# Strassen's seven products in the first SwiGLU of a hybrid encoder block on 8 cores

## What was changed

In nine of the eleven pairs of tiles (pairs 2 to 10, tiles 4 to 21; `PLAIN = 2`) gate and up projection of both tiles are one product of 2 x 2 blocks (two tiles by two halves of the 1024 features, against two halves of features by two halves of tokens), and it is made by Strassen's method in Winograd's form: seven products of blocks in place of eight. A block product is 4 x 3 matmuls of 264 columns that all add into one bank. They are called `a{j}.{n}` for the gate of pair j and `b{j}.{n}` for its up projection, n = 1 to 7.

What this needs: (1) The input has 1/rms multiplied in once (`normed`) and lies as seven blocks `xo`, four of them sums, each as hi and lo. So gates and silus need no scaling in these pairs. (2) For each pair and projection VectorE makes the three weight sums and the difference of 128 x 512 (`sum_weights`), and two pieces plus one block of 1536 columns are split. (3) The seven results are put together from PSUM by ScalarE (`copy_p1`) and VectorE (`take_first`, `take_u3`, `take_mid`, `take_last`), one after the other; `hid` is made in two parts (tokens low of one tile with high of the other, then the rest), and so are `hid_hi` and `hid_lo`. `hid_lo` is made by VectorE, no longer by POOL. (4) The down projection of a pair adds both tiles in PSUM, so VectorE adds 8 times per pair in place of 16. (5) There is one set of `hid_hi` and `hid_lo`: `hid_hi` of a pair waits for the last down of the pair before. (6) POOL's addition to the bias of the neighbourhood attention waits for the second add of the ninth pair's down tiles, which is made while TensorE works on the tenth pair; before it ran after the last tile of FFN1.

The operands take room: FFN1 has a ring of 11 slots in place of 26; eleven other places open only after the last up product `b10.3`, and three after the last down `d10.7`. The table has 42 slots in place of 44. Counted off it, 112 of the 192 loads are let go ahead of `ga`; nine of them wait for `b10.3`, five for `d10.7`.

```diff
+DUOS = FC // 2
+PLAIN = 2
+PRODUCT = {1: ("A11", "B11"), 2: ("A12", "B21"), 3: ("S4", "B22"), 4: ("A22", "T4"), 5: ("S1", "T1"),
+           6: ("S2", "T2"), 7: ("S3", "T3")}
...
+FIRST_UNITS = ("d0 d1 d2 d3 d4 d5 a1 d6 a2 a6 d7 a7 a5 a4 a3 b1 b2 b6 b7 b5 b4 b3").split()
+UNITS = ("a1 a2 a6 d0 a7 d1 a5 d2 a4 d3 a3 b1 d4 b2 b6 d5 b7 b5 d6 b4 d7 b3").split()
...
+        RING = 11
+        take(RING * 4 * PIECE)
...
-        RING = (nc.sbuf_usable_end - place[0]) // (4 * PIECE)
-        ring_at = take(RING * 4 * PIECE)
...
-                (early_at, 2 * 4 * PIECE, None, "lat1"),
-                (early_at + 2 * 4 * PIECE, 4 * PIECE, None, "nv"),
-                (h_own_at, 8 * SPLIT, None, "q"),
-                (na_PT_at, 8 * PAIRS * P, None, "uv2"),
-                (sq_sum_at, 3 * TILE, "uk0", None),
+                (early_at, 2 * 4 * PIECE, last_up, "lat1"),
+                (early_at + 2 * 4 * PIECE, 4 * PIECE, last_up, "nv"),
+                (x_hi_at + DK * TILE, x_lo_at - x_hi_at - DK * TILE, last_up, None),
+                (h_own_at, 8 * PIECE, last_up, "q"),
+                (down_hi_at, 8 * PIECE, last_down, None),
+                (na_PT_at, 8 * PAIRS * P, last_down, "uv2"),
...
+            def down(j, m):
+                begin(f"d{j}.{m}")
...
+                    if after in ("a", "b"):
+                        pe.wait_ge(last_sums, product(j + (after == "a"), after) + 1)
+                    else:
+                        pe.wait_ge(h_added, DK * j + after)
+                if m == 0:
+                    pe.wait_ge(hid_split, 2 * (j + 1))
+                    split_done(pe, f"d{2 * j + 1}")
+                for i in range(2):
+                    for n, (hi, right) in enumerate(((True, hid_hi), (True, hid_lo), (False, hid_hi))):
+                        w = weight(f"d{2 * j + i}", m)[0 if hi else 1]
+                        for a in range(2):
+                            mm = nc.tensor.matmul(banks(b)[:, a, :], w, right[:, 2 * i + a, :],
+                                                  start=i == 0 and n == 0, stop=i == 1 and n == 2)
...
+            def multiply(j, x, n):
...
+                elif n == 6:
+                    split_done(pe, f"{x}{j}.S")
+                elif n == 7:
+                    pe.wait_ge(p1_copied, q + 1)
+                elif n in (5, 4):
+                    pe.wait_ge(first_sums, q + 1)
+                elif n == 3:
+                    pe.wait_ge(mid_sums, q + 1)
+                if j == PLAIN and x == "a":
+                    pe.wait_ge(xo_split, X_ORDER.index(X_PLACE[right]) + 1)
+                b = BANK_OF[x][n]
+                for k in range(KH):
+                    at_ = X_PLACE[right]
+                    mm = three_products(ps[:, b, 0:HALF], operand(x, j, left, k), (xo_hi[:, at_, k, :], xo_lo[:, at_, k, :]),
+                                        k == 0, k == KH - 1)
...
+            def hidden_hi(j, late):
+
+                act.wait_ge(hid_ready, hid_count(j, late))
+                if j and not late:
+                    job(act, f"d{j - 1}.7")
...
+            def sum_weights(j, x):
...
+                tt(w_sum[x][:, 0, :], p1[:, 0:half], p1[:, half:], add).then_inc(ev("s1_s2"), 1)
+                tt(p1[:, 0:half], p0[:, 0:half], p1[:, 0:half], sub).then_inc(sums_done, 1)
+                eng.wait_ge(ev("s1_s2"), 2 * q + 1)
+                tt(w_sum[x][:, 1, :], w_sum[x][:, 0, :], p0[:, 0:half], sub).then_inc(ev("s1_s2"), 1)
+                eng.wait_ge(ev("s1_s2"), 2 * q + 2)
+                tt(w_sum[x][:, 2, :], p0[:, half:], w_sum[x][:, 1, :], sub).then_inc(sums_done, 1)
...
+            def take_first(j, x):
...
+                tt(to[:, 0:7:6, :], sums(x, (2, 6)), to[:, 4:5, :].broadcast_to([P, 2, HALF]), add).then_inc(first_sums, 1)
...
+                tt(to[:, 5, :], sums(x, (7,))[:, 0, :], to[:, 6, :], add).then_inc(u3_sums, 1)
...
+                tt(to[:, 3:5, :], sums(x, (5,)).broadcast_to([P, 2, HALF]), to[:, 5:7, :], add).then_inc(mid_sums, 1)
...
+                tt(to[:, 1:3, :], sums(x, (3, 4)), to[:, 4:6, :], add).then_inc(last_sums, 1)
...
-                gp.wait_ge(hid_hi_done, i + 1)
-                hi, lo = hid_parts[i == FC - 1]
-                nc.gpsimd.tensor_tensor(lo[:], hid[:], hi[:], ALU.subtract).then_inc(hid_split, 1)
...
+            gp.wait_ge(h_added, DK * (DUOS - 3) + 2)
```

More of the change, by code:

```diff
@@ L201, in build @@
[L201 to L208 removed]
+        BLOCK = 4 * KH * HALF
+        xo_lo_at, xo_hi_at = take(7 * BLOCK), take(7 * BLOCK)
+        xo = at("xo", xo_lo_at, [P, 7, KH, HALF])
+        xo_lo = at("xo_lo", xo_lo_at, [P, 7, KH, HALF], F32R)
@@ L479, in key_arrived, with three_products @@
             eng.wait_ge(ev(f"{name}_split"), 1)
+        def three_products(dst, w, r, first, last):
+            for n, (x, y) in enumerate(((w[0], r[0]), (w[0], r[1]), (w[1], r[0]))):
+                mm = nc.tensor.matmul(dst, x, y, start=first and n == 0, stop=last and n == 2)
+            return mm
         def three_passes(dst, w, r, first, last):
@@ new lines, in last_downs, with quarters @@
+            def last_downs():
+                j = DUOS - 1
+                def quarters(m, late):
+                    p = LAST_DOWN_PAIRS[m]
+                    for i, a in ((0, 1), (1, 0)) if late else ((0, 0), (1, 1)):
+                        for n, (hi, right) in enumerate(((True, hid_hi), (True, hid_lo), (False, hid_hi))):
+                            mm = nc.tensor.matmul(pair(p)[:, a, :], weight(f"d{2 * j + i}", m)[0 if hi else 1],
+                                                  right[:, 2 * i + a, :], start=not late and n == 0, stop=late and n == 2)
+                    return mm
+                pe.wait_ge(hid_split, 2 * j + 1)
+                pe.wait_ge(u3_sums, 2 * (DUOS - PLAIN))
+                split_done(pe, f"d{2 * j + 1}")
+                for m in range(DK):
+                    if m < 3:
+                        pe.wait_ge(h_added, DK * j)
+                        quarters(m, False)
+                pe.wait_ge(hid_split, 2 * (j + 1))
+                for m in range(DK):
+                    begin(f"d{j}.{m}")
+                    if m >= 3:
+                        pe.wait_ge(h_added, DK * j + m - 2)
+                        quarters(m, False)
+                    end(quarters(m, True), JOB_STEPS[f"d{j}.{m}"])
```

616 lines of the change are left out of this document (462 added, 154 removed).

## The program it belongs to

```python
def rmsnorm(x, g):
    xf = x.astype(jnp.float32)
    y = xf * lax.rsqrt(jnp.mean(xf * xf, axis=-1, keepdims=True) + EPS)
    return (y * g.astype(jnp.float32)).astype(x.dtype)

def swiglu(x, w_gate, w_up, w_down):
    return (jax.nn.silu(x @ w_gate) * (x @ w_up)) @ w_down
...
    h = jnp.concatenate([meta, x], axis=1)
    h = h + 0.5 * swiglu(rmsnorm(h, ffn1_norm[l]), ffn1_w_gate[l], ffn1_w_up[l], ffn1_w_down[l])   # 1024 -> 2816 -> 1024
    xn = rmsnorm(h, mix_norm[l])
    proj = xn @ w_in[l]
    ...
    h = h + merged @ w_out[l]
    h = h + 0.5 * swiglu(rmsnorm(h, ffn2_norm[l]), ffn2_w_gate[l], ffn2_w_up[l], ffn2_w_down[l])
    return h[:, N_META:]
```

## Where the time went without the edit

| what | us |
|---|---|
| device time, median of 2 runs | 608.78 (608.43 to 609.12) |
| the profiled execution | 608.86 |
| its span, on the slowest core (core 5) | 607.1 |
| its span on cores 0 and 1 | 598.4 |
| PE busy | 596.4 (98%), 4295 matmuls |
| PE loading weights, beside the matmuls | 507.9 (84%) |
| VectorE (DVE) busy | 355.9 (59%), 400 instructions |
| ScalarE (ACT) busy | 172.0 (28%) |
| GpSimd (POOL) busy | 115.3 (19%) |

### One profiled run, no edit

The page is one execution under the profiler, slowest core; times in us unless marked ns, Lnnn a source line. Parts: engine busy times, 40 slices in busy tenths (PEclk is TensorE's granted clock), DMA queues, the critical chain, the costliest instruction groups (busy, mean ns, idle before and its releaser), DMA issues.

```text
span 607.1 us, 9953 instructions; the slowest of 8 cores (598.4 to 607.1 us)
## 1 busy us (share of the span) xinstructions
PE 596.4 (98%) x4295; PEld 507.9 (84%) x4295; DVE 355.9 (59%) x400; ACT 172.0 (28%) x251; POOL 115.3 (19%) x71
## 2 busy tenths in 40 slices
PE   6999999999999999999999999999999999999997
PEld 6999999999999999999999999978788637533342
DVE  4976667776666777666676776687557664110000
ACT  5432222122122222212222222257334525120000
POOL 3221222121122212112221220450742000000000
...
DMA packets 30924, 102.02 MB, mean 168 GB/s; under 512 B 3616, under 2 KB 5152, under 8 KB 30880
## 3 DMA queue, kind: packets, MB, share of 16 engines
...
q10 hardware_dynamic: 544, 0.54, 0.3%
...
## 4 chain that ended last, share of the span: by engine, by line
PE 92%; DMA 4%; DVE 3%; ACT 0%; SPq 0%; issue 0%; DVEq 0%
PE ps L485 65%; PE ps L605 13%; DMA slot<-weights 4%; PE ps L492 3%; PE ps L802 2%; PE ps L660 2%; PE ps L704 1%; DVE xg_lo L1378 1%; PE ps L773 1%; PE ps L650 1%; PE ps L794 1%; DVE slot_lo L451 1%; DVE x_lo L1259 1%; PE ps L781 0%; PE ps L892 0%; PE ps L718 0%
## 5 line engine op out<-in xcount | busy, mean ns | idle before, releaser
L485 PE MATMUL ps<-x_hi,w_hi 128*128 128x264 f32 x704 | 145.6, 288 | 4.5 <-DVE slot_lo L451 4.2
L485 PE MATMUL ps<-x_lo,w_hi 128*128 128x264 f32 x704 | 144.0, 286 | 0.0
L485 PE MATMUL ps<-x_hi,slot_lo 128*128 128x264 f32 x704 | 143.8, 286 | 0.0
L451 DVE TENSOR_TENSOR slot_lo<-slot,w_hi 128x1024 fp32r<-128x1024 f32 (+1 forms) x68 | 109.1, 1631 | 36.7 <-ACT w_hi L446 36.5
L1300 DVE SCALAR_TENSOR_TENSOR h<-ps,h 128x528 f32<-128x528 f32 x176 | 124.0, 707 | 4.5 <-DVE gate_n L1286 0.2
L485 PEld LDWEIGHTS ps<-x_hi,w_hi 128*128 128x128 f32 x704 | 110.2, 190 | 5.9 <-issue 4.7
L485 PEld LDWEIGHTS ps<-x_lo,w_hi 128*128 128x128 f32 x704 | 110.3, 190 | 0.0
L485 PEld LDWEIGHTS ps<-x_hi,slot_lo 128*128 128x128 f32 x704 | 110.2, 190 | 0.0
L446 ACT ACTIVATE w_hi<-slot 128x1024 fp32r<-128x1024 f32 (+1 forms) x68 | 69.4, 1025 | 76.2 <-PE ps L485 74.5
L1545 POOL TENSOR_TENSOR hid_lo<-hid,hid_hi 128x528 fp32r<-128x528 f32 x21 | 45.0, 2141 | 189.9 <-ACT hid_hi L1003 189.9
L485 PE MATMUL ps<-hid_hi,w_hi 128*128 128x264 f32 x336 | 69.3, 288 | 0.0
...
## 6 DMA issues: line engine op xcount, KB each, us to landing
...
```

Source lines behind the costliest of these rows:

```text
L451: nc.vector.tensor_tensor(lo_part(PIECES[c][0])[:, cols], slot(PIECES[c][0])[:, cols], w_hi[:, c % SPLITS, cols], ALU.subtract).then_inc(l ...
L485: mm = nc.tensor.matmul(dst[:, a, :], x, y[:, a * HALF:(a + 1) * HALF], start=first and n == 0, stop=last and n == 2)
```

## A guess before measuring

TensorE was taken to bound FFN1 and weight loads the tail; 608.9 - 26.4 (matmuls) + 6.4 (way in) + 6.6 (loads) = 595.5 us, in a range from 587 to 607.

## Measured

New time over old: 0.9749, so faster.

The changed kernel takes 593.77 us (median of 9 runs, 593.31 to 594.13) against 609.27 for the kernel before in the same runs; the ratio is 0.9749 with a 95% interval of 0.9739 to 0.9760. The forecast was 595.5 in a range from 587 to 607. The profiled execution took 593.94 us, its slowest core 592.1.

What follows compares the result with a forecast made beforehand.

Steps and rivals of the forecast that it cites:

- VectorE, 27.8 us a pair in the sum: Steady FFN1 pairs: VectorE's work summed to 27.8 us against TensorE's 32.2, so TensorE stays the bound with 4.4 to spare.
- The rival without overlap: VectorE's instructions do not overlap: 30.3 us a pair, the way in costs 10.2 in place of 6.4, 599 us; chance 0.15.
- the slower rival: VectorE bounds the nine pairs, a split costing 1.66 us: 37.0 us a pair, 43 more in all, 639 us; chance 0.05.
- The tightest chain: Steady pairs, from product b3's end to the pair's first down projection: 3.1 us, covered by 4.4 of the next pair's products.
- the small stalls: Rival: each pair stalls 0.5 to 1.3 us if the chain's spare is eaten, 600 to 607 us; chance 0.08.
- The way in: Five TensorE waits in FFN1, four entering the first seven-product pair and one at FFN1's end: together 6.4 us, upper end 10.2.
- (a): Start of d1.0: the second plain pair's hid_hi may be written only after d0.7, so TensorE idles 2.2 us.
- (b) to (e): TensorE waits before a3, b5 and b3 and at FFN1's end: 1.6, 0.8, 0.9 and 0.9 us.
- (b): Wait before a3 in the first seven-product pair: VectorE needs 24.3 us, TensorE is there after 22.7, so 1.6 us.
- The loads: Tail from ga on: 80 weight loads in place of 76 still to come, 6.6 us more; range 0 to 11.
- The clock of the mixer: Mixer: its granted clock, 0.99 then 0.81 on core 5, was let fall 20 us after FFN1's end, as before.
- The kinder tail: Rival: the clock falls at a time of the run, 591.7 us, or on no core, 587; chance 0.17.

Runs made afterwards that it cites:

- experiment 2: Changed kernel with product 1 of each pair and projection made twice, 216 matmuls more: 620.65 us, ratio 1.0169 to the kernel before.
- experiment 1: Kernel before with four slots fewer in its ring (17 in place of 21), nothing else changed: 617.63 us, ratio 1.0121.
- later groups: Experiments 5 to 12, variants of the changed kernel run on other chips beside the kernel before; the mixer took 71.5 us in place of 78.6.
- experiment 4: Changed kernel with ten more additions of 512 columns per pair on VectorE, from the third of the nine pairs on: 630.02 us, ratio 1.0322.

## Review

### Why the prediction held, and the step that missed

- **TensorE is the bound of FFN1, a matmul is worth its full 0.122 us.** Shown in both directions: 216 matmuls fewer in the change, 216 put back in experiment 2. A steady pair's matmuls came 0.1213 apart, not 0.1221.
- **VectorE, 27.8 us a pair in the sum.** 27.74 were measured in a whole pair. Splits of 1024 took 1.22 us as taken, and the weight sums at 102.32, 102.92 and 103.53 us start 0.60 to 0.61 apart while each lasts 0.68, as in the rows they were priced by. The Trainium skill (VectorE: DVE Perf Modes, "The DRAIN you can't avoid") has the next instruction start only when the pipe is empty, and adds that one which is not held starts earlier; these rows are the second case. The rival without overlap, at 30.3 a pair and 599, falls: with four more additions a pair would then have been at 33 and longer than TensorE's, and it was not. One reading of the prediction was too coarse: the 1.66 us that the slower rival takes for a split is a mean of unlike ones. Before, two splits in a row took 3.48 us where POOL's `hid_lo` began behind the start of the first, in place of 2.36 alone; the first took 1.21 of it, the second 2.35. In these rows the price beside POOL is the wait of one instruction, and not a factor on all:

```profile
150.93 3.48 DVE L451 TENSOR_TENSOR slot_lo<-slot,w_hi 128x1024 fp32r<-128x1024 f32 x2
151.08 2.24 POOL L1545 TENSOR_TENSOR hid_lo<-hid,hid_hi 128x528 fp32r<-128x528 f32 x1 [9.73 <-ACT hid_hi L1003]
```

- **The tightest chain, covered with 1.3 us to spare.** No gap in any pair behind the first; the small stalls did not come.
- **The way in, 6.4 us.** All five gaps where they were put, 5.1 to 5.5 us. (a) was right within 0.2; (b) to (e) were each 0.2 to 0.7 too long. What the list lacked is what follows a gap: the clock fell behind (a) on three cores, 1.1 us each (about 1.5 less what gap (b) gave back), among them the slowest. This is the step that missed: the prediction named a fall of the clock inside FFN1 as a sign that it was wrong, and gave it no price. That FFN1's end came out 0.9 us from the forecast is in part luck: on core 2 the gaps were 1.3 us shorter, and 0.1213 in place of 0.1221 us a matmul is another 1.9 us less over nine pairs, which hid the fall. (These three come to 1.7 us under the forecast; where the other 0.8 us lie stays open.)
- **The loads, four more and 6.6 us.** 80 issues against 76, and 126.4 us of tail on core 5 became 132.1 on core 2: 5.7. By itself (experiment 1) the same count cost 7.3, with an interval of 6.0 to 8.8.
- **The clock of the mixer falls 20 us behind FFN1's end.** It did: 0.98 until 401 us and 0.81 after. The kinder tail fell away in the runs that were timed. In the later groups the changed kernel's mixer took 71.5 us at a full clock, as that of the kernel before did on its cores 0 and 1 (71.7); so that belongs to the chip and the execution, not to the change.
- **The slower rival.** Its mechanism is real; what it had wrong is that a pair is as long as VectorE's work. From 33.7 us a pair VectorE was to eat the gain. With 34.20 us of work the pairs of experiment 4 were 35.8 us long, and 37.4 where the clock fell behind a gap of 2 us, and the kernel was 3.2% slower than before.

Sum, from core 5 before to core 2 now: 608.9 - 20.9 (FFN1's end, 402.2 to 381.3) + 0.3 (mixer) + 5.7 (tail) = 594.0 in the profiled execution, against 608.9 - 26.4 + 6.4 + 6.6 = 595.5.
